# RWKV stage of a hybrid decoder step: the receptance projection moved ahead of the output products, the key projection moved to the end of the step

## The chip, the cores and the metric

The kernel runs on the 8 cores of one Trainium2 chip. Each core works on one prompt sequence of 2048 tokens (1024 channels) and on four sample sequences of one token. The cores run the same program and exchange nothing. The metric is the device time in microseconds (us) of the slowest core.

## The reference, cut to what matters

One layer: normalised input `h`, three groups of windowed attention and an RWKV-7 time mixing on the same input, a gated merge, an output projection, a feed-forward part. The change lies in the time mixing alone:

```
proj = einsum('btd,dc->btc', h, w_in)          # 1024 channels in; r, k, v of 1024 columns each,
                                               # and three narrow ones (decay, rate, gate: 64, 64, 160)
xm = pf + (shifted - pf) * mu_shift            # token shift of every projected column
r, k, v, xw, xa, xg = split_cols(xm, ...)
decay = exp(-exp(-softplus(-(w0 + tanh(xw) @ w2)) - 0.5));  a = sigmoid(a0 + xa @ a2)
gate = sigmoid(xg) @ g2
kk = normalise(k * k_k);  k = k * (1 + (a - 1) * k_a)
S_t = S_{t-1} * w_t + (S_{t-1} @ -kk_t)(kk_t * a_t)' + v_t k_t';   y_t = S_t @ r_t
out = (groupnorm(y) + bonus(r, k, v)) * gate
```

The kernel computes the recurrence in blocks of 64 tokens: Gram matrices of the scaled rows, the inverse of a unit lower triangular 64x64 matrix by repeated squaring (six rounds), and then right-hand side, solve, state and output products.

## The kernel before, in words

The program has one part per engine, each a list written out by hand in a fixed order; an engine does its list strictly in order and waits on counters of the others. Every operation adds one to the counter of its engine (`DP` TensorE, `DV` VectorE, `DA` ScalarE, `DG` GpSimd); `pe.wait_ge(*DV.to("mr", e))` makes TensorE wait until VectorE has done `mix_r(e)`. No planner is involved: the order in the lists is the schedule.

The stage is a software pipeline of steps t = -8 to 38 over 32 units. A unit e is one group of 128 channels (two heads) with 512 tokens for the projections, and one block of 128 tokens with four such groups for the recurrence (p, c). In step t TensorE projects the keys and values of unit t-1 and the receptances of unit t, inverts the triangular matrices of unit t-5, does state and outputs of unit t-6, and gate and bonus of unit t-10. So steps 0 to 4 hold projections alone, steps 5 to 31 all of it (27 steps with a projection `proj_r(t)` beside recurrence work), and from step 33 on no projection is left.

A projection (`proj`, 8 matmuls of 128x128 by 128x512, bf16) fills a bank of PSUM: `proj_r` and `proj_v` bank E0, `proj_k` bank E1. ScalarE then takes a scaled copy (`scaled_r`, `scaled_k`, `scaled_v`; tiles `tmr`, `tmk`, `tmv`), and VectorE mixes bank and copy (`mix_r`, `mix_k`, `mix_v`; tiles `rr`, `kq`, `Vf`), after which the bank is free. `low_proj` is the narrow projection of decay and rate (k = 0), gate (k = 1) and rest of the gate (k = 2); it runs in steps 0 to 15 where t%4 is 0, 1 or 2. k = 0 and 1 use bank E1, k = 2 bank E0; their mix is `low_mix` ("ml"). `proj_k(e)` waits for "ml" of its own unit where t%4 is 0 or 1, `proj_r(e)` where it is 2. `proj_k(e)` also waits for `a_rows(e-1)` ("A"), which reads bank E1 after `norm_rows(e-1)`. `proj_r(e)` also waits for "VtE" of unit e-5, a copy that ScalarE makes in the first half of the step.

The order of TensorE around the change, from the middle of step t on: L4 and NW4 (fourth squaring round; `step_L`, `step_NW`), `outputs_a(t-6)`, `norm_rows(t-1)`, `rhs(t-5, 0)`, `outputs_b(t-6)`, L5, NW5, `low_proj(t, 1 or 0)`, `proj_r(t)`, NW6, `lower(t-4)`; and then, as step t+1, `proj_k(t)`, `gram_b`, `solve`, `proj_v(t)`, `state`, NW1, L1, `rhs`, `last_tokens`, `gram_k`, `decay`, `rate`, L2, NW2.

`gram_b` writes the PSUM banks that VectorE's `evac_W(p, 5)` (tile `Wf`) reads after NW6: it waits for `DV.to("W", p-1, 5)`.

VectorE's list over the same time is `evac_W(.., 5)`, in some steps `low_half`, then `mix_r(t)`, `mask_L0`, `centre_y`, `mask_G1`, `mix_k(t)`, `half_state` (tile `M`), `var_y`, `mix_v(t)`, `bonus_v`, `mask_G2` (tile `G`), `key_scale`, `evac_W(.., 1)`. NW1 waits for `mask_G1`, NW2 for `mask_G2`, `decay` for `mix_v`. ScalarE's list has `evac_L(t-5, 5)`, `low_scaled(t, 0)`, `evac_Rh`, `low_scaled(t, 1)`, `scaled_r(t)`, `scaled_k(t)`, `evac_Uu`, `scaled_v(t)`. Neither list is touched by the change, nor are those of GpSimd and SyncE, which carry their DMAs. VectorE's `low_mix(t, 0 or 1)` stands ahead of `evac_W(.., 5)`, and `low_mix(t, 2)` behind `norm_inverse(t-1)`, which needs `norm_sum(t-1)` of TensorE.

Of the kernel before, what the change touches and what calls it, by code (L numbers as in the profile page):

```python
# [81 lines left out]
def build(tables):  # L82
# [55 lines left out]
    with ExitStack() as st:  # L138
# [848 lines left out]
        def low(u, k):  # L987
            return 0 <= u < NU // 2 and u % 4 == k
# [11 lines left out]
        def hv(hp):  # L1000
            return slice(hp * 64, (hp + 1) * 64)
# [260 lines left out]
        def D_tensor(pe):  # L1262
            def mm(out, lhsT, rhs, start=True, stop=True):
                return pe.matmul(out, lhsT=lhsT, rhs=rhs, start=start, stop=stop, skip_group_check=True)  # L1264

            def chunk_ready(e):
                cg = e // 4
                if e % 4 == 0:
                    pe.wait_ge(d_hc[cg % 2], 16 * (cg // 2 + 1))
                if e == 0:  # L1270
                    pe.wait_ge(d_ws[4], 64)
                if e // 4 == 4:
                    pe.wait_ge(d_ws[e % 4], 48)

            def proj(e, lt, bk, *key):
                cg = e // 4
                for kc in range(8):
                    ins = mm(pb[bk][0:wide(lt), :], Ws[:, kc, lt * 128:lt * 128 + wide(lt)], hc[cg % 2][:, kc, :], kc == 0, kc == 7)
                ins.then_inc(*DP.by(*key))
# [23 lines left out]
            def proj_r(e):  # L1303
                if not 0 <= e < NU:
                    return
                chunk_ready(e)
                if low(e, 2):
                    pe.wait_ge(*DV.to("ml", e))
                if e >= 5:
                    pe.wait_ge(*DA.to("VtE", e - 5))  # L1310
                elif e >= 1:
                    pe.wait_ge(*DA.to("alT", e - 1))
                proj(e, e % 4, E0, "Pr", e)

            def proj_k(e):
                if not 0 <= e < NU:
                    return
                chunk_ready(e)
                if low(e, 0):
                    pe.wait_ge(*DV.to("ml", e))  # L1320
                if low(e, 1):
                    pe.wait_ge(*DV.to("ml", e))
                if e >= 1:
                    pe.wait_ge(*DV.to("A", e - 1))
                proj(e, 4 + e % 4, E1, "Pk", e)
# [81 lines left out]
            def gram_b(p):  # L1407
                if not 0 <= p < NU:
                    return
                if p % 4 == 0:  # L1410
                    pe.wait_ge(*DV.to("A", p + 3))
                    pe.wait_ge(*DV.to("Bf", p + 3))
                    pe.wait_ge(*DG.to("R", p + 3))
                if p >= 1:
                    pe.wait_ge(*DV.to("W", p - 1, 5))
                grams(p, Bf, "G1")
# [64 lines left out]
            def powers_ready(p, k):  # L1481
                if k == 1:
                    pe.wait_ge(*DV.to("mG1", p))
                    pe.wait_ge(*DV.to("mL0", p))
                else:
                    pe.wait_ge(*DA.to("L", p, k - 1))
                    if k < 6:
                        pe.wait_ge(*DA.to("N", p, k - 1))

            def step_NW(p, k):  # L1490
                if not 0 <= p < NU:
                    return
                powers_ready(p, k)
                if k > 1:
                    pe.wait_ge(*(DG if k == 2 else DV).to("W", p, k - 2))
                if k == 1:
                    pe.wait_ge(*DV.to("mG1", p))
                    pass
                elif k == 2:
                    pe.wait_ge(*DV.to("mG2", p))  # L1500
                    pass
                elif k == 3:
                    pe.wait_ge(*DA.to("N", p, 2))
                    pe.wait_ge(*DV.to("W", p, 1))
                    pass
                elif k == 4:
                    pe.wait_ge(*DA.to("N", p, 3))
                    pe.wait_ge(*DV.to("W", p, 2))
                    pass
                elif k == 5:  # L1510
                    pe.wait_ge(*DA.to("N", p, 4))
                    pe.wait_ge(*DV.to("W", p, 3))
                    pass
                else:
                    pe.wait_ge(*DV.to("W", p, 4))
                    pass
                lo = slice(1 if k == 6 else 0, 1 if k == 1 else 2)
                for g in range(8):
                    for hp in range(2):
                        ins = mm(S01[hv(hp), g, lo, :], Lt[hv(hp), g, :], NW[hv(hp), g, lo, :] if k > 1 else G1[p % 2][hv(hp), g, lo, :])  # L1520
                ins.then_inc(*DP.by("NW", p, k))
# [38 lines left out]
            def solve(c, j):  # L1560
                if not 0 <= c < NU:
                    return
                pe.wait_ge(*DA.to("Rh", c, j))
                pe.wait_ge(*DV.to("W", c, 5))
                for a_ in range(4):
                    for hp in range(2):
                        ins = mm(pb[C0_][hv(hp), 256 + a_ * 64:256 + (a_ + 1) * 64], Wf[c % 2][hv(hp), j * 4 + a_, :], Rh[hv(hp), a_, :])
                ins.then_inc(*DP.by("sl", c, j))
# [27 lines left out]
            def outputs(c, turn):  # L1596
                cg, q, b_ = c // 4, c % 4, c % 2
                for a_ in range(4):
                    for k in range(3):
                        for hp in range(2):  # L1600
                            j = hp ^ turn
                            lhsT, rhs_ = ((AR[cg % 3][hv(hp), a_, 1, toks(q, j)], M0[2 * (c % 2) + j][hv(hp), a_, :]),
                                          (G1[b_][hv(hp), j * 4 + a_, 1, :], Uu[j][hv(hp), a_, :]),
                                          (G2[b_][hv(hp), j * 4 + a_, 1, :], Vt2[b_][hv(hp), j * 4 + a_, :]))[k]
                            ins = mm(pb[C2][hv(j), (2 * a_ + hp) * 64:(2 * a_ + hp + 1) * 64], lhsT, rhs_, k == 0, k == 2)
                return ins

            def outputs_a(c):
                if not 0 <= c < NU:
                    return  # L1610
                pe.wait_ge(*DA.to("Uu", c, 1))
                pe.wait_ge(*DV.to("Mh", c))
                if c >= 4:
                    pe.wait_ge(*DV.to("ob", c - 4))
                elif c >= 1:
                    pe.wait_ge(*DA.to("yE", c - 1))
                outputs(c, 0).then_inc(*DP.by("yA", c))
# [80 lines left out]
            pe.wait_ge(d_dc, 64)  # L1698
            pe.wait_ge(d_dcp, 64)
            for t in range(-8, NU + 7):  # L1700
                proj_k(t - 1)
                gram_b(t - 5)
                solve(t - 6, 0)
                if t == NU + 5:
                    late_bonus()
                turn_state(t - 7)
                proj_v(t - 1)
                state(t - 6, 0)
                step_NW(t - 5, 1)
                step_L(t - 5, 1)  # L1710
                bonus(t - 10)
                rhs(t - 6, 1)
                if t == NU + 5:
                    late_gate(LAST)
                last_tokens(t - 1)
                gram_k(t - 5)
                decay(t - 1)
                rate(t - 1)
                step_L(t - 5, 2)
                step_NW(t - 5, 2)  # L1720
                solve(t - 6, 1)
                turn_y(t - 10)
                turn_v(t - 5)
                turn_bk(t - 5)
                state(t - 6, 1)
                step_L(t - 5, 3)
                step_NW(t - 5, 3)
                low_proj(t, 2)
                gate(t - 10)
                norm_sum(t - 1)  # L1730
                step_L(t - 5, 4)
                step_NW(t - 5, 4)
                outputs_a(t - 6)
                norm_rows(t - 1)
                rhs(t - 5, 0)
                outputs_b(t - 6)
                if t == NU + 5:
                    for o in range(LAST + 1, NU):
                        late_gate(o)
                step_L(t - 5, 5)  # L1740
                step_NW(t - 5, 5)
                low_proj(t, 1)
                low_proj(t, 0)
                proj_r(t)
                step_NW(t - 5, 6)
                lower(t - 4)
            for o in range(LAST, NU):
# [1275 lines left out]
```

## Time and profile before

| | us |
|---|---|
| median of 3 runs | 2337.41 (2336.48 to 2563.13) |
| the profiled execution | 2339.72 |
| its span, slowest core (core 4) | 2338.2 |
| RWKV stage in it, first projection to last output product | 650.3 to 1523 |
| TensorE busy in the span | 2037.6 (87%) |
| VectorE, ScalarE, GpSimd busy | 1272.9, 982.0, 621.9 |
| granted TensorE clock, mean of core 4 | 0.938 |

"Busy" is the union of the intervals of an engine's instructions. The clock is the share of full speed that was granted to TensorE. In a row of the timeline, the bracket gives the idle time of the engine just before the row and who ended it. The rows of TensorE name output and inputs: `ps<-t_hc,t_Wr` is a projection, `ps<-t_NW,t_Lt` with 64x64 is NW6 and with 64x128 NW2 to NW5, `ps<-t_AR,t_Bf` is `gram_b`, `ps<-t_AR,t_Kf` `gram_k`, `ps<-t_G,t_Lt` NW1, `ps<-t_ident,t_dinv` `norm_rows`. Some matmuls have no record: x7 for a projection is 8.

### The profile page before, as it was taken

The page shows a single profiled execution, that of the slowest core. Times are in us where ns is not written, and L with a number is a line of the kernel's source. Part 1 is how long each engine was busy: PE and PEld are TensorE (multiplying, and loading weights), DVE is VectorE, ACT ScalarE, POOL GpSimd, SP SyncE. Part 2 cuts the span into 40 slices and gives each one's busy share as a digit, 9 for nine tenths or more (in the row PEclk, how much of TensorE's full clock was granted, in tenths as well). Part 3 has the DMA queues.
Part 4 walks back from the last instruction along what each step waited for, and adds up shares of the span by engine and source line. Part 5 has one row for each costly group of instructions (what it writes and reads, how often), then busy time and mean ns, then how long its engine had stood idle before and what let it go on. Part 6 is the DMA issues. An engine that isn't in the chain of part 4 may idle for free.

```text
span 2338.2 us, 64247 instructions; the slowest of 8 cores (2313.6 to 2338.2 us)
## 1 busy us (share of the span) xinstructions
PE 2037.6 (87%) x22997; PEld 1188.3 (51%) x23179; DVE 1272.9 (54%) x2111; ACT 982.0 (42%) x2243; POOL 621.9 (27%) x804
## 2 busy tenths in 40 slices
PE   2799999887558899999989996779999999999998
PEld 1455454443225666656656665545444455555443
DVE  3575665788546777787877875424344422222222
ACT  5466566556324656555556563311122321111111
POOL 0344232344312343443334442200101011111000
PEclk9999999999778999999989997669999999999999
DMA  9832602631120001341010007350333264553132
GB/s 233 183 113 96 125 37 59 139 117 49 51 58 24 21 15 31 41 69 32 21 30 16 18 10 126 79 102 23 109 117 82 82 109 55 58 62 45 64 113 86
DMA packets 152178, 169.69 MB, mean 73 GB/s; under 512 B 74524, under 2 KB 120220, under 8 KB 151232
## 3 DMA queue, kind: packets, MB, share of 16 engines
q1 hardware_dynamic: 66848, 122.27, 16.3%
q0 software_dynamic: 85024, 43.29, 15.0%
q8 instruction: 197, 3.23, 0.6%
q14 instruction: 109, 0.89, 0.1%
HBM read 157.95 MB, written 50.88 MB: 89 GB/s over the span
## 4 chain that ended last, share of the span: by engine, by line
PE 64%; DVE 14%; issue 9%; ACT 5%; DMA 3%; POOL 3%; DVEq 1%; SPq 0%; ACTq 0%; POOLq 0%
PE ps L1264 24%; PE ps L2753 13%; PE ps L2631 8%; PE ps L2796 7%; PE ps L477 4%; DVE t_nr L750 3%; PE ps L2616 2%; POOL t_kb L707 1%; DMA t_Axst<-x 1%; ACT t_Pq L639 1%; PE ps L2400 1%; DVE t_t2k L736 1%; DVE t_oq L787 1%; DVE t_t1k L735 1%; DMA num_scr<-t_nr 1%
## 5 line engine op out<-in xcount | busy, mean ns | idle before, releaser
L1264 PE MATMUL ps<-t_hc,t_Wr 128*128 128x512 bf16 (+1 forms) x804 | 196.5, 388 | 29.0 <-DMA t_bo<-bo 14.8
L2855 DVE TENSOR_TENSOR t_actT<-t_sgl,ps 128x410 bf16<-128x410 f32 (+1 forms) x110 | 64.1, 582 | 233.2 <-PE ps L2753 233.2
L477 PE MATMUL ps<-t_W,t_hT 128*128 128x512 bf16 x736 | 177.2, 388 | 11.7 <-issue 5.0
L2753 PE MATMUL ps<-t_hF,t_WG 128*128 128x410 bf16 (+1 forms) x880 | 170.9, 336 | 1.0 <-DMA t_WG<-w_gate 1.0
L2753 PE MATMUL ps<-t_hF,t_WU 128*128 128x410 bf16 (+1 forms) x880 | 170.9, 336 | 0.0
L639 ACT ACTIVATE t_Pq<-ps,t_nm 128x256 bf16<-128x256 f32 (+1 forms) x384 | 158.9, 442 | 22.5 <-DVE t_mx L758 14.2
L2796 PE MATMUL ps<-t_Wd,t_actT 128*128 128x512 bf16 (+1 forms) x733 | 160.7, 379 | 0.9 <-issue 0.2
L2805 ACT ACTIVATE t_sgl<-ps 128x410 f32<-128x410 f32 (+1 forms) x110 | 56.4, 513 | 239.4 <-PE ps L2753 239.4
L648 ACT COPY t_Pk<-ps 128x1024 bf16<-128x1024 bf16 (+1 forms) x96 | 82.5, 860 | 174.3 <-PE ps L526 174.3
L1264 PEld LDWEIGHTS ps<-t_hc,t_Wr 128*128 128x128 bf16 (+1 forms) x864 | 78.4, 99 | 113.4 <-issue 33.5
L1964 DVE TENSOR_TENSOR t_NW<-ps,t_NW 128x512 bf16<-128x512 f32 x128 | 88.4, 690 | 84.6 <-ACT t_NW L1900 67.5
L1264 PE MATMUL ps<-t_NW,t_Lt 64*64 64x128 bf16 (+1 forms) x2560 | 104.1, 224 | 31.6 <-issue 6.7
L2631 PE MATMUL ps<-t_hc,t_Wg 128*128 128x512 bf16 x501 | 120.5, 393 | 7.9 <-SPq L162 6.9
L1900 ACT CAST t_NW<-ps 128x512 bf16<-128x512 f32 x128 | 75.0, 586 | 122.8 <-PE ps L1264 122.7
L477 PEld LDWEIGHTS ps<-t_W,t_hT 128*128 128x128 bf16 x768 | 89.1, 123 | 72.2 <-issue 13.5
L2753 PEld LDWEIGHTS ps<-t_hF,t_WG 128*128 128x128 bf16 x880 | 85.0, 97 | 68.3 <-issue 1.4
L2753 PEld LDWEIGHTS ps<-t_hF,t_WU 128*128 128x128 bf16 x880 | 85.2, 97 | 67.9 <-issue 0.3
L2796 PEld LDWEIGHTS ps<-t_Wd,t_actT 128*128 128x128 bf16 (+1 forms) x748 | 72.5, 97 | 89.1 <-issue 0.9
L1264 PEld LDWEIGHTS ps<-t_NW,t_Lt 64*64 64x64 bf16 x2560 | 81.8, 114 | 54.5 <-issue 52.2
L707 POOL TENSOR_TENSOR t_kb<-t_t1k,t_t2k 128x512 bf16<-128x512 f32 x48 | 60.9, 1269 | 172.3 <-DVE t_t2k L736 99.5
L705 POOL TENSOR_TENSOR t_qb<-t_t1q,t_t2q 128x512 bf16<-128x512 f32 x48 | 64.4, 1342 | 158.7 <-DVE t_t2q L736 158.7
L1907 ACT CAST t_Lt<-ps 128x512 bf16<-128x512 f32 x160 | 94.7, 592 | 22.4 <-PE ps L1264 22.4
(376 smaller groups left out, 4407.2 us busy)
## 6 DMA issues: line engine op xcount, KB each, us to landing
t_hc<-hT_scr SPq DMA_DIRECT2D x12, 1024.0 KB, 6.9
kv_p<-t_kv SPq DMA_DIRECT2D x21, 512.0 KB, 2.7
num_scr<-t_nr SPq DMA_DIRECT2D x32, 264.0 KB, 3.0
t_nr<-num_scr SPq DMA_DIRECT2D x16, 528.0 KB, 4.0
t_Axst<-x SPq DMA_DIRECT2D x16, 512.0 KB, 12.6
t_Rx<-x SPq DMA_DIRECT2D x16, 512.0 KB, 5.2
x_scr<-t_Rx SPq DMA_DIRECT2D x16, 512.0 KB, 2.8
t_Yx<-x_scr SPq DMA_DIRECT2D x16, 512.0 KB, 4.5
```

What stands on the lines that cost most here:

```text
L477: ins = pe.matmul(pb[M1_ if j == 1 else M0_], lhsT=hT[:, kc, tok0:tok0 + d * 127 + 1:d], rhs=W3[k % 2][j][:, kc, :], start=(kc == 0), stop ...
L639: ins = a.activation(out=Pq[u][:, hh, c0:256], in_=pb[4 + 2 * u + hh % 2][:, hh // 2 * 256 + c0:hh // 2 * 256 + 256], func=AF.Exp, scale=0 ...
L648: a.copy(out=Pk[u][:, :, k0:2, :], in_=pbh[T0_].rearrange("p (h k q) -> p h k q", h=4, k=2)[:, :, k0:2, :]).then_inc(*BA.by("PT", b, u))
L707: p.tensor_tensor(out=kb[t % 2][:], in0=t1k[:], in1=t2k[:], op=ALU.add).then_inc(*BG.by("kb", t))
L750: v.tensor_reduce(out=row[:, 0, 520 + 4 * u:524 + 4 * u].rearrange("p (j e) -> p e j", e=2), in_=sc[:, :, :, c0:256], axis=AX.X, op=ALU.ma ...
L1264: return pe.matmul(out, lhsT=lhsT, rhs=rhs, start=start, stop=stop, skip_group_check=True)
L1900: a.copy(out=NW[:, :, 0, :], in_=S01[:, :, 0, :]).then_inc(*DA.by("N", p, k))
L1907: a.copy(out=Lt[:].rearrange("p g t -> p (g t)"), in_=S2[:, :]).then_inc(*DA.by("L", p, k))
L1964: return v.tensor_tensor(out=out, in0=in0, in1=in1, op=op)
L2631: ins = pe.matmul(pb[j], lhsT=W[:, kc, c0:c0 + 128], rhs=src[:, kc, :], start=(kc == 0), stop=(kc == nk - 1), skip_group_check=True)
L2753: ins = pe.matmul(pb[2 * (k % 2) + j][:, 0:n_], lhsT=W[f % 2][:, kc, :], rhs=hF[:, kc, hc0:hc0 + n_], start=(kc == 0), stop=(kc == 7), ski ...
L2796: ins = pe.matmul(pb[4 + 2 * (q % 2) + hf][0:nrow(i), :], lhsT=actT[:, f, i * 128:i * 128 + nrow(i)], rhs=Wd[:, f, hf * 512:(hf + 1) * 512 ...
```

## The change

Two calls move in TensorE's list, and nothing else changes. `proj_r(t)` goes from behind `low_proj` to between NW4 and `outputs_a`. `proj_k(t-1)`, at the head of the step, goes one place back as `proj_k(t)`: to where `proj_r(t)` stood, ahead of NW6 and `lower`, instead of behind them. Every call does the same matmuls with the same waits as before, on the same banks.

```diff
             for t in range(-8, NU + 7):
-                proj_k(t - 1)
                 gram_b(t - 5)
                 solve(t - 6, 0)
...
                 norm_sum(t - 1)
                 step_L(t - 5, 4)
                 step_NW(t - 5, 4)
+                proj_r(t)
                 outputs_a(t - 6)
                 norm_rows(t - 1)
                 rhs(t - 5, 0)
...
                 step_NW(t - 5, 5)
                 low_proj(t, 1)
                 low_proj(t, 0)
-                proj_r(t)
+                proj_k(t)
                 step_NW(t - 5, 6)
                 lower(t - 4)
```

## Rows read from the trace of the kernel before

**Rows 1.** The page: busy time and share of each engine, then the chain's engines.

```profile
PE 2037.6 (87%) x22997; PEld 1188.3 (51%) x23179; DVE 1272.9 (54%) x2111; ACT 982.0 (42%) x2243; POOL 621.9 (27%) x804
PE 64%; DVE 14%; issue 9%; ACT 5%; DMA 3%; POOL 3%; DVEq 1%; SPq 0%; ACTq 0%; POOLq 0%
```

**Rows 2.** Windows from NW6 to NW6: busy per engine, PEclk, DMA; steps 26, 28.

```profile
1242.37:1265.01 22.64, 20.96 (x459) 14.19 (x462) 18.91 (x33) 13.97 (x26) 9.94 (x14) 1.00 0.03 9
1287.48:1310.62 23.14, 21.98 (x459) 15.24 (x461) 18.99 (x34) 13.89 (x26) 9.94 (x14) 0.93 0.06 21
```

**Rows 3.** Timeline of PE, step 26: start us, us, what, [idle before <-releaser].

```profile
1242.37 0.44 PE L1264 MATMUL ps<-t_NW,t_Lt 64*64 64x64 bf16 x16
1242.99 1.90 PE L1264 MATMUL ps<-t_hc,t_Wr 128*128 128x512 bf16 x8
1244.82 0.63 PE L1264 MATMUL ps<-t_AR,t_Bf 64*64 64x128 bf16 x16
1245.74 1.67 PE L1264 MATMUL ps<-t_hc,t_Wr 128*128 128x512 bf16 x7 [0.16 <-DVE t_yt L2202]
1247.68 0.44 PE L1264 MATMUL ps<-t_G,t_Lt 64*64 64x64 bf16 x16
1251.53 0.64 PE L1264 MATMUL ps<-t_NW,t_Lt 64*64 64x128 bf16 x16
1259.17 0.63 PE L1264 MATMUL ps<-t_NW,t_Lt 64*64 64x128 bf16 x16
1263.41 1.67 PE L1264 MATMUL ps<-t_hc,t_Wr 128*128 128x512 bf16 x7 [0.16 <-issue]
```

**Rows 4.** Timeline of DVE beside it.

```profile
1243.06 0.69 DVE L1964 TENSOR_TENSOR t_Wf<-ps,t_NW 128x512 bf16<-128x512 f32 x1 [0.33 <-PE ps L1264]
...
1246.78 0.74 DVE L1973 SCALAR_TENSOR_TENSOR t_kq<-ps,t_omm_c,t_tmk 128x512 f32<-128x512 f32 x1
1247.96 0.42 DVE L1964 TENSOR_TENSOR t_M<-ps,t_Mst 128x256 bf16<-128x256 f32 x1 [0.44 <-PE ps L1264]
...
1250.15 1.22 DVE L1964 TENSOR_TENSOR t_G<-ps,t_maskG 128x1024 bf16<-128x1024 f32 x1
```

**Rows 5.** Timeline around NW6 of step 35, no projections: NW6, then `gram_b`.

```profile
1484.05 0.44 PE L1264 MATMUL ps<-t_NW,t_Lt 64*64 64x64 bf16 x16 [1.12 <-ACT t_Rh L1868]
...
1485.57 0.82 PE L1264 MATMUL ps<-t_AR,t_Bf 64*64 64x128 bf16 x16 [0.76 <-DVE t_Wf L1964]
```

**Rows 6.** Timeline of DVE, beginning of step 10 (two mixes without idle).

```profile
846.75 0.73 DVE L1973 SCALAR_TENSOR_TENSOR t_kq<-ps,t_omm_c,t_tmk 128x512 f32<-128x512 f32 x1
847.40 0.41 DVE L1964 TENSOR_TENSOR t_M<-ps,t_Mst 128x256 bf16<-128x256 f32 x1
```

**Rows 7.** Timeline of PE, step 14: `last_tokens`; later `low_proj(14, 2)` and the gate.

```profile
950.92 0.76 PE L1264 MATMUL ps<-t_Wr 128*128 128x8 bf16 x24
...
959.57 1.90 PE L1264 MATMUL ps<-t_hc,t_Wr 128*32 128x512 bf16 x8
961.39 1.13 PE L1264 MATMUL ps<-t_xg,t_g2a 128*128 128x512 f32 x2
```

**Rows 8.** Timeline of step 12: `low_proj` and `proj_r` together, then copy and mix.

```profile
914.19 3.40 PE L1264 MATMUL ps<-t_hc,t_Wr 128*128 128x512 bf16 x15 [0.16 <-issue]
915.96 0.69 ACT L1755 ACTIVATE t_tml<-ps,t_mu_c 128x512 f32<-128x512 f32 x1 [1.20 <-PE ps L1264]
916.82 0.75 DVE L1973 SCALAR_TENSOR_TENSOR t_lw<-ps,t_omm_c,t_tml 128x512 f32<-128x512 f32 x1 [0.59 <-ACT t_tml L1755]
```

**Rows 9.** Timeline of step 14: NW4 and `low_mix(14, 2)`.

```profile
965.04 0.63 PE L1264 MATMUL ps<-t_NW,t_Lt 64*64 64x128 bf16 x16
965.31 0.74 DVE L1973 SCALAR_TENSOR_TENSOR t_xh<-ps,t_omm_c,t_tml 32x512 f32<-32x512 f32 x1
```

**Rows 10.** Timeline of PE, start-up: `norm_rows` of steps 1 and 3, `proj_r(2)`.

```profile
666.47 1.98 PE L1264 MATMUL ps<-t_ident,t_dinv 128*64 128x128 f32 x16 [3.49 <-DVE t_dinv L2092]
...
688.63 3.40 PE L1264 MATMUL ps<-t_hc,t_Wr 128*128 128x512 bf16 x15 [0.88 <-DVE t_xh L1973]
...
701.86 1.98 PE L1264 MATMUL ps<-t_ident,t_dinv 128*64 128x128 f32 x16 [2.88 <-DVE t_dinv L2092]
```

## The prediction

> **What bounds the kernel now.** I read the page's first and fourth parts, then one step of the stage by windows, then that step's timeline on TensorE and on VectorE. The page says that TensorE is busy for 87% of the span and holds 64% of the chain that ends last; VectorE is next with 54% and 14% [rows 1]. A step of the RWKV stage, from one NW6 to the next, takes 22.64 us, of which TensorE works 20.96 and VectorE 18.91 [rows 2]. The rest of TensorE's time is made of short pauses of 0.16 and the like between groups [rows 3]. So TensorE's list is the bound, and since the change neither adds nor removes a matmul, a step can only become shorter where an idle pause is filled, and becomes longer where a new one opens. The question is what each projection covers in its old place and in its new one.
>
> What the old `proj_k` covers: after NW6 (1242.37) VectorE must read the bank (`Wf`, 1243.06 to 1243.75) before `gram_b` may write it. TensorE spends that time on `proj_k` (from 1242.99) and comes to `gram_b` at 1244.82, with nothing left to wait for [rows 3, 4]. Where no projection stands there, in step 35, `gram_b` starts 1.52 us after NW6 with an idle of 0.76 put down to `Wf` [rows 5].
>
> **The change part by part.**
>
> 1. *`proj_r` ahead of `outputs_a`.* No pause of TensorE between NW4 and the old `proj_r` is long enough to take a projection: from NW4 at 1259.17 to `proj_r` at 1263.41 lie 4.24 us [rows 3], and they hold the output products, `norm_rows`, `rhs`, L5 and NW5 back to back. Its own price is that of another projection put into the stream, 961.39 - 959.57 = 1.82 us [rows 7]. Bounds: nothing, if the stretch waits for ScalarE and VectorE anyway (rival A), and 3.6, if all 8 matmuls run at half clock. I take 1.8, as the rows show the stretch full: 27 x 1.8 = +48.6 us. Behind it everything down to NW5 comes 1.8 later, VectorE's and ScalarE's work on it too, and in the same order. Its result is used no sooner: `scaled_r` stays behind `evac_L(.., 5)` on ScalarE, and `mix_r` behind `evac_W(.., 5)` on VectorE. No DMA is issued by TensorE, and no queue of SyncE or GpSimd is passed; the loads of the next chunk of `hc` are two or more steps ahead.
>
> 2. *`proj_k` in the place of `proj_r`.* Between NW5 and NW6 stands one projection as before, so the ScalarE and VectorE copies that NW6 needs are still covered: 0.
>
> 3. *No projection between `lower` and `gram_b`.* `gram_b` comes at NW6 + 1.52 [rows 5] instead of + 2.45 (1244.82 - 1242.37) [rows 3]. That is 0.93 earlier, of 1.66 taken out; 0.73 is a new wait for `evac_W(.., 5)`, with `solve`, `proj_v` and `state` queued behind it. What is late next is VectorE, whose list is nearly gapless from `Wf` on. Its `half_state` waited 0.44 for TensorE and started at 1247.96 [rows 4]; without a wait it follows `mix_k` by 847.40 - 846.75 = 0.65 [rows 6], and `mask_G1` before it can start 0.12 sooner, so it starts at 1246.78 - 0.12 + 0.65 = 1247.31. VectorE gains 0.65 and no more, and `mask_G2` (1250.15, 1.22 long, end 1251.37) holds NW2 (1251.53) already now [rows 3, 4]. So a plain step gets back 0.64, and NW2 comes 8.52 behind NW6 instead of 1251.53 - 1242.37 = 9.16. Four kinds of steps:
>    - 13 plain steps: 0.64 each, 8.3.
>    - 6 steps with `last_tokens` (steps 15, 16, 29 to 32) and nothing of the next two kinds: TensorE has 0.76 more to do ahead of `gram_k` [rows 7], VectorE is not late, and most of the 0.93 comes through: 0.85 each, 5.1.
>    - 3 steps in which `low_half` lengthens VectorE's list (after steps 8, 12 and 20): 0.45 each, 1.4.
>    - 5 steps after 9, 13, 16, 17 and 21 in which VectorE runs without idle already, as in step 10 [rows 6]: 0.1 each, 0.5.
>
>    Together -15.3 us. Bounds: 0, and 27 x 0.93 = -25.
>
> 4. *`proj_k` right behind `low_proj`.* Both write bank E1, so `proj_k` must wait for copy and mix of `low_proj`. In step 12 the 15 recorded matmuls are `low_proj` and the old `proj_r`; `low_proj` ends at about 915.9, its copy starts at 915.96, its mix ends at 916.82 + 0.75 = 917.57 [rows 8]. In the old order `proj_r` and NW6 filled that; now TensorE stands for 917.65 - 915.9 = 1.75 us, and NW6 behind it. Steps 5, 8, 9, 12, 13: 5 x 1.75 = +8.8 us. Bounds: 0 and 10.
>
> 5. *`proj_r` behind `low_proj(t, 2)`.* It must wait for the mix into `xh`, which ends at 965.31 + 0.74 = 966.05; NW4 starts at 965.04 and is off the array some 0.5 later [rows 9]. A wait of 0.5 in steps 6, 10 and 14, with `outputs_a` queued behind it: +1.3 us.
>
> 6. *Steps 0 to 4, projections alone.* `proj_r` of steps 1, 3 and 4 falls into the wait of `norm_rows` for VectorE, of 3.49 and 2.88 us [rows 10], and costs nothing there: -1.8 each. In steps 0, 1 and 4 `proj_k` waits 1.75 behind `low_proj` as in 4, which takes back the gain of two and adds 1.6 in step 0. In step 2 `proj_r` waits for `xh` (ready 688.6), and now `norm_rows(1)` is queued behind it: +1.4. Sum +1.5; bounds -4 and +5.
>
> Sum: 48.6 - 15.3 + 8.8 + 1.3 + 1.5 = +44.9 us on the profiled execution's 2339.7 (span 2338.2 and 1.5 around it), 2384.6. The median of the runs shown lies 2.3 lower, so I forecast 2382, a ratio of 1.019.
>
> **The clock.** Step 26 had the full clock (2.4 GHz) and took 22.64; step 28 had 0.93 of it, that is, a short stretch at 1.2 GHz, and took 23.14 [rows 2]. About 15 of the 27 steps are like step 28. I take their number and price as unchanged, though the new order changes both stretches of small matmuls. The Trainium skill, "TensorE: Matmul & The Clock Gate", section "A second HAM failure mode: psum-queue depth-cycling", says that short idles between groups of matmuls can make the clock go back and forth, and that it is the throughput that suffers. By that rule, with a new wait of 0.73 in every step, the time would end above my sum; it is rival B.
>
> **The rivals.**
>
> A. *Not slower: the inserted `proj_r` is free.* Place: between NW4 and L5. If the chain NW4, ScalarE's copies, `evac_W(.., 3)`, NW5 set the time there, the projection would fill a wait. It decides from the point where that chain is longer than TensorE's own 4.24 us. For it: the busy time of matmuls is modelled. Against it: the stretch has no pause near 1.8 us; all idle of the step is 22.64 - 20.96 = 1.7 [rows 2]. Then 1. falls away: 2382 - 48.6 = 2333. Chance 0.09.
>
> B. *Clock worse.* At 0.93 a step of 23.14 loses 1.6 us of clock, of which only 0.5 reaches the step [rows 2], because small products stand there. If the wide matmuls of `proj_r` take that place, 1.0 more is paid in 15 steps: +15, 2397. For it: the waits that this change adds. Chance 0.17.
>
> C. *Clock better or waits partly hidden.* `proj_r` cuts the long stretch of small products in two; if it keeps the full clock in the 15 steps, -0.5 x 15, and with half of 4. hidden behind `evac_W(.., 4)`, -4: 2370. Chance 0.18.
>
> D. *The change does not do what it says:* the receptances are ready earlier, but nobody takes them earlier. This is part of the forecast; a gain from it (an earlier `mix_r`) would need another order on VectorE.
>
> **How the numbers follow.** Forecast 0.54 (its own range 2372 to 2392), A 0.09, B 0.17, C 0.18, others 0.02. The predicted time is the forecast's. The range leaves out A and the far end of B: 2358 to 2402. A difference of under 2%, 47 us, is what a measurement here can barely tell from none; the line is at 2384, just above my forecast. Slower by over 2%: B, and 0.4 of the forecast, 0.39. Within 2%: the rest of it, C and A, 0.59. Faster: 0.02.
>
> **What would show it.** In the trace of the changed kernel: `gram_b` at NW6 + 1.5 with an idle of 0.7 to 0.8 put down to `Wf` (3); a plain step of about 23.8 us at full clock against 22.64 (1 and 3); an idle of 1.7 before `proj_k` in steps 8, 9, 12 and 13, put down to VectorE's `lw` or `xg` (4); one of 0.5 before `proj_r` in steps 10 and 14, by `xh` (5); `norm_rows` of steps 1 and 3 with an idle of some 1.7 or less (6). The forecast is wrong if the pause before NW5 shows that the stretch from NW4 to NW5 grew by much less than 1.8 us, if NW2 comes earlier against NW6 than 8.5, or if the share of clock in steps 5 to 31 moves by more than 0.03.

## The result, and the profile after

The changed kernel takes 1.0187 times the time of the kernel before, with a 95% interval of 1.013 to 1.0243. On the median of 2337.41 us that is 2381 us, and the forecast was 2382. (The plain medians shown beside the ratio, 2436.9 and 2348.26 us, also hold executions in which one half of the chip ran at a lower clock; the ratio leaves those out.) The interval lies on the slow side of 1 and on both sides of 1.02.

In the profiled execution the medians of the two dies are 2374.9 and 2375.1 us, against 2330.0 and 2332.5 before: +44.9 and +42.6. Core 4, whose rows stand ahead of the prediction, went from 2338.2 to 2376.3; the slowest core is now core 1. The last line below is the page's, and answers to [rows 1]:

```profile
core 1: 2397.4 us, clock 0.936
...
die 0 (median of its cores): 2374.9 us, clock 0.945
die 1 (median of its cores): 2375.1 us, clock 0.948
...
PE 2091.9 (87%) x23179; PEld 1181.2 (49%) x23179; DVE 1265.8 (53%) x2111; ACT 981.0 (41%) x2243; POOL 608.3 (25%) x804
```

TensorE is still the bound, with the same share of a longer span. Its busy time seems to have grown by 54 us, but the kernel before has 182 matmuls without a record (22997 of 23179), and busy time counts a matmul that waits inside a group, so this is not where the 44 us are read. They are read in the steps.

**Where the time went.** The same cut through all 8 cores, mean in us: from the first projection to NW6 of step 5, 99 before and 111 after (ranges 98.2 to 100.2, and 105.4 to 115.5); the 26 steps from there to NW6 of step 31, 634 and 670 (628.5 to 640.0, and 661.3 to 680.9). So +12 up to step 5, where the prediction's terms add up to 5 (1.5 of the start-up, and 1.8 + 1.75 of step 5), and +36 behind it, where they add up to 40. The whole program is 46.5 longer in the mean of the 8 cores, so the rest of it is some 2 shorter. That the total was met to a microsecond is luck: these misses have opposite signs.

The 26 steps cut at the starts of NW6, NW2, NW4 and NW5, summed, mean of the 8 cores, whatever their clock:

| stretch | change, us | in the prediction |
|---|---|---|
| NW6 to NW2 | -17.2 | -15.3 (for 27 steps) |
| NW2 to NW4 | -2.5 | 0 |
| NW4 to NW5 | +47.6 | 26 x 1.8 + 1.3 = 48.1 |
| NW5 to NW6 | +8.4 | 4 x 1.75 = 7.0 |

So each of the four stretches moved as its term said, with the term's size met within 3 us.

Steps 26 and 28 by windows, the counterpart of [rows 2], on core 1:

```profile
1303.95:1327.56 23.61, 21.69 (x464) 14.16 (x463) 18.66 (x33) 13.94 (x26) 9.15 (x14) 1.00 0.03 9
1357.15:1380.48 23.33, 21.57 (x463) 14.13 (x463) 18.45 (x33) 13.88 (x26) 9.14 (x14) 1.00 0.07 20
```

Step 26, at full clock in both, grew by 0.97 us; the forecast of a plain step was 23.8. Step 28, which had 0.93 of the clock on core 4 before, has all of it here and takes 0.19 more than there. Step 26 on TensorE, the counterpart of [rows 3] (start, duration, idle before the row and who ended it):

```profile
1303.95 0.44 PE L1264 MATMUL ps<-t_NW,t_Lt 64*64 64x64 bf16 x16
...
1305.48 0.64 PE L1264 MATMUL ps<-t_AR,t_Bf 64*64 64x128 bf16 x16 [0.83 <-DVE t_Wf L1964]
...
1308.68 0.44 PE L1264 MATMUL ps<-t_G,t_Lt 64*64 64x64 bf16 x16 [0.24 <-issue]
...
1310.33 0.64 PE L1264 MATMUL ps<-t_AR,t_Kf 64*64 64x128 bf16 x16
...
1312.52 0.63 PE L1264 MATMUL ps<-t_NW,t_Lt 64*64 64x128 bf16 x16
...
1320.06 0.64 PE L1264 MATMUL ps<-t_NW,t_Lt 64*64 64x128 bf16 x16
1320.63 1.90 PE L1264 MATMUL ps<-t_hc,t_Wr 128*128 128x512 bf16 x8
...
1325.16 0.64 PE L1264 MATMUL ps<-t_NW,t_Lt 64*64 64x128 bf16 x16 [0.17 <-DVE t_AR L1964]
1325.72 1.90 PE L1264 MATMUL ps<-t_hc,t_Wr 128*128 128x512 bf16 x8
1327.56 0.44 PE L1264 MATMUL ps<-t_NW,t_Lt 64*64 64x64 bf16 x16
```

and VectorE beside it, the counterpart of [rows 4]:

```profile
1304.64 0.69 DVE L1964 TENSOR_TENSOR t_Wf<-ps,t_NW 128x512 bf16<-128x512 f32 x1
...
1307.10 1.22 DVE L1964 TENSOR_TENSOR t_G<-ps,t_maskG 128x1024 bf16<-128x1024 f32 x1
...
1308.90 0.42 DVE L1964 TENSOR_TENSOR t_M<-ps,t_Mst 128x256 bf16<-128x256 f32 x1
...
1311.14 1.23 DVE L1964 TENSOR_TENSOR t_G<-ps,t_maskG 128x1024 bf16<-128x1024 f32 x1
```

Read from the top. `gram_b` comes at NW6 + 1.53 with an idle of 0.83 put down to `Wf`: the new wait that the text named, where `proj_k` used to lie. NW1 comes at NW6 + 4.73 (5.31 before [rows 3]), NW2 at + 8.57 (9.16 before). The projection behind NW4 has no idle in front of it, and from NW4 to NW5 lie 5.10 us. In step 26 of the kernel before, NW5 started 3.44 behind NW4 (1259.17 [rows 3]):

```profile
1262.61 0.64 PE L1264 MATMUL ps<-t_NW,t_Lt 64*64 64x128 bf16 x16 [0.36 <-issue]
```

So in this step the insertion costs 1.66, and the new order gives back 0.59. The projection itself takes 1.83 (1320.63 to 1322.46); a part of it went into the idle ahead of NW5, 0.36 before and 0.17 now. Step 26 is the mildest of the steps in this: over steps 15 to 31, on the cores that had the full clock there, NW4 to NW5 took 3.1 to 3.4 before and takes 5.0 to 5.2 now, and the median step grew by 1.90.

### The profile page after: what moved, and what is told of

Read it like the earlier page. It is cut to its first block, busy times and chain, and to the rows that moved or that the text cites. A ratio compares the mean times of both kernels' runs of the same rounds, so it can differ in the third digit from the quotient of the medians.

```text
span 2397.4 us, 64429 instructions; the slowest of 8 cores (2362.4 to 2397.4 us)
## 1 busy us (share of the span) xinstructions
PE 2091.9 (87%) x23179; PEld 1181.2 (49%) x23179; DVE 1265.8 (53%) x2111; ACT 981.0 (41%) x2243; POOL 608.3 (25%) x804
## 4 chain that ended last, share of the span: by engine, by line
PE 65%; DVE 15%; issue 8%; ACT 4%; DMA 3%; POOL 3%; DVEq 1%; SPq 0%; ACTq 0%; POOLq 0%
PE ps L1264 25%; PE ps L2753 13%; PE ps L2631 8%; PE ps L2796 7%; PE ps L477 5%; DVE t_nr L750 3%; PE ps L2616 2%; POOL t_kb L707 2%; ACT t_Pq L639 1%; DMA t_Axst<-x 1%; DVE t_t2k L736 1%; DVE t_Wf L1964 1%; PE ps L2400 1%; DVE t_oq L787 1%; DVE t_t1k L735 1%
## 5 line engine op out<-in xcount | busy, mean ns | idle before, releaser
L1264 PE MATMUL ps<-t_hc,t_Wr 128*128 128x512 bf16 (+1 forms) x864 | 240.3, 429 | 44.4 <-DMA t_bo<-bo 15.8
L477 PE MATMUL ps<-t_W,t_hT 128*128 128x512 bf16 x768 | 192.6, 401 | 5.3 <-ACT t_Vr L675 2.1
L1264 PEld LDWEIGHTS ps<-t_hc,t_Wr 128*128 128x128 bf16 (+1 forms) x864 | 84.0, 106 | 157.8 <-issue 91.2
```

What stands on the lines that cost most here:

```text
L477: ins = pe.matmul(pb[M1_ if j == 1 else M0_], lhsT=hT[:, kc, tok0:tok0 + d * 127 + 1:d], rhs=W3[k % 2][j][:, kc, :], start=(kc == 0), stop ...
```

## The experiments

All figures are ratios to the kernel before, measured beside each run on the same chip, where its own median was 2345.1, 2349.7 and 2345.1 us; 0.001 is 2.3 us. The bracket is the 95% interval. `k_head(e)` says whether `proj_k(e)` stands at the head of the next step (old place), `r_early(e)` whether `proj_r(e)` stands ahead of `outputs_a` (new place); where they are false, `proj_r(t)` and then `proj_k(t)` stand behind `low_proj`, ahead of NW6.

**1. `e1_k_moved_alone`: only `proj_k` leaves the head of the step.**

```diff
-                proj_k(t - 1)
                 gram_b(t - 5)
...
                 proj_r(t)
+                proj_k(t)
                 step_NW(t - 5, 6)
```

> proj_r stays in its old place, proj_k(t) follows it ahead of NW6 (no projection between lower and gram_b). My account: two projections stand between NW5 and NW6 (+1.7 us a step there), gram_b waits for the Wf copy of VectorE (NW6 + 1.5) and NW2 comes at NW6 + 8.5 instead of 9.2, so a plain step gets 1.0 to 1.1 longer; in the steps with low_proj(t, 0 or 1), proj_r covers the copy and mix of low_proj, so no wait before proj_k; steps 0 to 4 as before. Sum +26 to +32 us, ratio 1.011 to 1.014. Rival (the cost of the change is the insertion ahead of the output products, not the open place before gram_b): 0 to +8 us, ratio under 1.004.

Measured: 1.0125 [1.0093, 1.0156], +29 us. TensorE around NW6:

```profile
1313.16 3.63 PE L1264 MATMUL ps<-t_hc,t_Wr 128*128 128x512 bf16 x16
1316.72 0.44 PE L1264 MATMUL ps<-t_NW,t_Lt 64*64 64x64 bf16 x16
...
1318.25 0.63 PE L1264 MATMUL ps<-t_AR,t_Bf 64*64 64x128 bf16 x16 [0.83 <-DVE t_Wf L1976]
```

Both projections stand in one piece ahead of NW6, and `gram_b` waits 0.83 for `Wf`, to the hundredth as in the changed kernel. In a plain step NW5 to NW6 takes 4.12 us instead of 2.40, and NW2 comes 0.6 earlier against NW6: 27 steps at 1.72 - 0.6 would be 30. So 29 of the 44 us are paid as soon as `proj_k` leaves the place where it covers the copy and stands in the full stretch, with `proj_r` where it always was; the other 15 come with the new place of `proj_r`, in the start-up and in the steps with a narrow projection (runs 3 and 4).

**2. `e2_r_moved_alone`: only `proj_r` goes ahead of the outputs.**

```diff
                 step_NW(t - 5, 4)
+                proj_r(t)
                 outputs_a(t - 6)
...
-                proj_r(t)
                 step_NW(t - 5, 6)
```

> proj_r(t) ahead of outputs_a, proj_k stays at the head of the step, so nothing but low_proj stands between NW5 and NW6. My account: NW6 now waits for ScalarE's copy after NW5 and VectorE's evac_W(4), about 1.2 us, so a plain step grows by 1.7 - 0.5 = 1.2 us; gram_b does not wait; in the five steps with low_proj(t, 0 or 1) it covers NW6 and only some 1 us is paid, before proj_k; steps 0 to 4 as in the changed kernel (+10 by its trace). Sum +38 to +46 us, ratio 1.016 to 1.020. Rival (the cost lies in moving proj_k alone, an early proj_r is free): +0 to +10 us.

Measured: 1.0185 [1.016, 1.021], +43 us.

```profile
1329.27 0.63 PE L1264 MATMUL ps<-t_NW,t_Lt 64*64 64x128 bf16 x16 [0.17 <-DVE t_AR L1976]
1331.26 0.44 PE L1264 MATMUL ps<-t_NW,t_Lt 64*64 64x64 bf16 x16 [1.36 <-DVE t_NW L1976]
...
1330.33 0.68 DVE L1976 TENSOR_TENSOR t_NW<-ps,t_NW 128x512 bf16<-128x512 f32 x1
```

Without a projection between NW5 and NW6, TensorE stands 1.36 us for VectorE's copy of NW5, which starts at 1330.33 and is 0.68 long. It confirms step 2 of the prediction from the other side: the change puts `proj_k` there and so pays nothing. It also settles rival A: NW4 to NW5 is 51 us longer here over the 26 steps (mean of 8 cores; 48 in the changed kernel), so a projection put into the place ahead of the outputs is not free.

**3. `e3_low_steps_old_order`: the changed order only where the step has no narrow projection.**

```diff
             def r_early(e):
-                return True
+                return not (low(e, 0) or low(e, 1) or low(e, 2))
```

In the other steps `proj_r` and then `proj_k` stand behind `low_proj`.

> As the changed kernel, but in the steps with any low_proj (t from 0 to 14 with t%4 of 0, 1, 2) proj_r stays behind low_proj, with proj_k behind it. My account: the waits of proj_k and proj_r for the mix of low_proj vanish, and with them 5 x 1.75 and 3 x 0.5 in steps 5 to 14 and most of what steps 0 to 4 lost: steps 6 to 31 about 8 us shorter and steps 0 to 5 about 11 us shorter than in the changed kernel, sum against before +24 to +30 us, ratio 1.010 to 1.013. Rival (these waits are covered, the loss of the early steps is the clock's): as the changed kernel, +40 to +46, ratio 1.017 to 1.020.

Measured: 1.013 [1.0101, 1.0158], +30 us, 13 less than the change. In steps 8, 9, 12 and 13 the changed kernel needs 28.1, 28.4, 28.5 and 30.3 us (mean of 8 cores) and this one 26.2, 25.9, 27.8 and 28.8: 6.6 us together, against 7.0 in the sum (4 x 1.75). From the first projection to NW6 of step 5 it needs 101 us, 10 less than the changed kernel, and the other 22 steps are 3 longer. What is waited for is seen in the changed kernel, at the `proj_k` of step 12, right behind `low_proj`, and at the `proj_r` of step 14:

```profile
961.44 1.89 PE L1264 MATMUL ps<-t_hc,t_Wr 128*128 128x512 bf16 x8 [1.96 <-DVE t_lw L1973]
...
1014.70 3.43 PE L1264 MATMUL ps<-t_hc,t_Wr 128*128 128x512 bf16 x8 [0.60 <-DVE t_xh L1973]
```

**4. `e4_startup_alone`: the changed order in steps 0 to 4, the old one from step 5.**

```diff
             def k_head(e):
-                return False
+                return e >= 5
             def r_early(e):
-                return True
+                return e < 5
```

> The changed order in steps below 5, the old one from step 5 on. By the sum of the prediction +1.5 us (ratio 1.0006). By the trace of the changed kernel, in which the stretch from the first projection to the first gram_b took 10.7 us longer on core 4, +9 to +12 us (ratio 1.004 to 1.005), with step 2 the largest part (some 6 us).

Measured: 1.0035 [1.0011, 1.0059], +8 us where the prediction's sixth term had 1.5 and its upper bound was 5. The rows of the changed kernel's start-up on core 4 show why; [rows 10] is the same stretch before:

```profile
677.14 5.30 PE L1264 MATMUL ps<-t_hc,t_Wr 128*128 128x512 bf16 x16 [1.97 <-DVE t_xg L1973]
...
693.98 3.19 PE L1264 MATMUL ps<-t_hc,t_Wr 128*128 128x512 bf16 x7 [1.99 <-DVE t_xh L1973]
697.10 1.96 PE L1264 MATMUL ps<-t_ident,t_dinv 128*64 128x128 f32 x16
700.09 1.89 PE L1264 MATMUL ps<-t_hc,t_Wr 128*128 128x512 bf16 x8 [1.02 <-DVE t_AR L1964]
...
712.19 1.09 PE L1264 MATMUL ps<-t_ident,t_dinv 128*64 128x128 f32 x16 [1.69 <-DVE t_dinv L2092]
715.28 5.42 PE L1264 MATMUL ps<-t_hc,t_Wr 128*128 128x512 bf16 x16 [1.99 <-DVE t_AR L1964]
```

From the first projection to the first `gram_b` core 4 needs 89.3 us instead of 78.6 (mean of the 8 cores: 86.8 instead of 79.5). There are two kinds of new idle in front of projections: behind the narrow projection (`xg`, `xh`: 1.97 and 1.99), and in steps 2 and 3 behind `norm_rows`, where `proj_k` waits for `a_rows` (`AR`: 1.02 and 1.99) because both use bank E1. The second kind was not in the sum. The old `proj_r` had lain over it; in its new place it lies ahead of `norm_rows` instead and fills that wait, as predicted (712.19: 1.69 left). The gain was there and was handed back one instruction later. The worst step is step 2 (+6.7 us, 1.4 predicted). A part of that is the clock. The step by windows, from one `decay` to the next, before and changed:

```profile
680.67:696.08 15.41, 10.47 (x59) 5.18 (x61) 9.48 (x16) 5.96 (x10) 4.63 (x10) 1.00 0.01 2
...
684.29:706.42 22.13, 15.57 (x60) 7.26 (x61) 9.44 (x16) 5.95 (x10) 4.60 (x10) 0.69 0.00 1
```

Before, all 8 cores had the full clock here and needed 15.4 us; in the changed kernel they had 0.69 to 0.91 of it and need 19.8 to 22.1. `proj_r` waits 1.99 for `xh` and then runs 7 recorded matmuls in 3.19 and `norm_rows` in 1.96, where 1.67 and 1.09 are what they take in the faster rows of the same start-up. Even the core with 0.91 of the clock needs 4.4 more than before, so waits are the larger part, and 2.4 or more of core 4's 6.7 go with the clock. Why the clock falls there was not tested.

**5 and 6. `e5_changed_centre_early` and `e6_before_centre_early`: VectorE's `centre_y` ahead of the copy `Wf`,** in the changed kernel and in the kernel before.

```diff
                 mean_y(t - 6)
+                centre_y(t - 6)
                 low_mix(t, 0)
...
                 mask_L0(t - 4)
-                centre_y(t - 6)
                 mask_G1(t - 4)
```

> The changed kernel with centre_y of VectorE moved from between mask_L0 and mask_G1 to behind mean_y, ahead of evac_W(.., 5). My account (VectorE's list from Wf to mask_G2 holds NW2 in the changed order): with 0.6 us less on that list, mask_G2 and NW2 come 0.3 to 0.6 us sooner against NW6 (8.0 to 8.2 instead of 8.57 in a plain step), and the kernel is 8 to 14 us faster than the changed one, ratio to the kernel before 1.013 to 1.016. Rival (TensorE and ScalarE hold NW2): NW2 stays at 8.5, ratio 1.017 to 1.020.

Measured: 1.034 [1.03, 1.0379]. A miss, and on the wrong side of the change itself.

> The kernel before with the same move of centre_y. My account: there TensorE's own list sets the time, VectorE waits 0.44 for it in front of half_state; only the five or so steps in which VectorE runs without idle get shorter, by 0.2 to 0.4: 0 to -3 us, ratio 0.998 to 1.000. Rival (VectorE's list holds the kernel before too): -8 to -14 us, ratio 0.994 to 0.997.

Measured: 1.0004 [0.9977, 1.0032], as expected. The changed kernel with the move (TensorE, VectorE, GpSimd around NW6):

```profile
1365.47 0.44 PE L1264 MATMUL ps<-t_NW,t_Lt 64*64 64x64 bf16 x16
...
1368.35 0.63 PE L1264 MATMUL ps<-t_AR,t_Bf 64*64 64x128 bf16 x16 [2.19 <-DVE t_Wf L1976]
...
1366.07 1.54 DVE L2214 SCALAR_TENSOR_TENSOR t_yt<-t_ym,t_yt 128x512 f32<-128x512 f32 x1
1367.53 0.68 DVE L1976 TENSOR_TENSOR t_Wf<-ps,t_NW 128x512 bf16<-128x512 f32 x1
...
1365.79 1.27 POOL L1108 TENSOR_TENSOR t_Kf<-t_kf,t_dec 128x512 bf16<-128x512 f32 x1
```

and the kernel before with the same move:

```profile
1314.29 0.44 PE L1264 MATMUL ps<-t_NW,t_Lt 64*64 64x64 bf16 x16
1314.91 1.90 PE L1264 MATMUL ps<-t_hc,t_Wr 128*128 128x512 bf16 x8
1316.74 0.63 PE L1264 MATMUL ps<-t_AR,t_Bf 64*64 64x128 bf16 x16
...
1315.00 0.69 DVE L2214 SCALAR_TENSOR_TENSOR t_yt<-t_ym,t_yt 128x512 f32<-128x512 f32 x1
1315.61 0.68 DVE L1976 TENSOR_TENSOR t_Wf<-ps,t_NW 128x512 bf16<-128x512 f32 x1
...
1315.69 1.26 POOL L1108 TENSOR_TENSOR t_Kf<-t_kf,t_dec 128x512 bf16<-128x512 f32 x1
```

The expectation took what is put ahead of `Wf` as hidden. In the kernel before it is: `Wf` comes late (NW6 + 1.32), but `gram_b` still starts at NW6 + 2.45 without idle, because `proj_k` lies over it. In the changed order nothing does: `Wf` starts at NW6 + 2.06 instead of + 0.69, `gram_b` waits 2.19 instead of 0.83, and in the steps like this one NW2 comes 1.0 later against NW6 than in the changed kernel (median of the steps with the full clock up to NW2). So the failed expectation became the clearest pair of the study.

It also shows a link that I had not followed. `centre_y` starts at NW6 + 0.6 to 0.7 in both runs, but takes 1.54 us in the one and 0.69 in the other: in the changed order GpSimd's `Kf` is already running. `Kf` stands in GpSimd's list behind the carry of `tmr`, which needs ScalarE's `scaled_r`, which needs `proj_r`. The kernel before, step 26, ScalarE and GpSimd:

```profile
1242.54 0.69 ACT L1755 ACTIVATE t_tmr<-ps,t_mu_c 128x512 f32<-128x512 f32 x1 [0.92 <-PE ps L1264]
...
1243.72 1.27 POOL L1108 TENSOR_TENSOR t_Kf<-t_kf,t_dec 128x512 bf16<-128x512 f32 x1
```

and the changed kernel:

```profile
1303.08 0.71 ACT L1755 ACTIVATE t_tmr<-ps,t_mu_c 128x512 f32<-128x512 f32 x1
...
1304.28 1.26 POOL L1108 TENSOR_TENSOR t_Kf<-t_kf,t_dec 128x512 bf16<-128x512 f32 x1
```

Against NW6, `scaled_r` went from + 0.17 to - 0.87, and `Kf` from + 1.35 to + 0.33. In the changed kernel itself that harms nothing: all 32 `centre_y` of core 1 take 0.67 to 0.69 there.

**7. `e7_r_behind_outputs`: the changed kernel with `proj_r` one place later, behind `outputs_b`.**

```diff
-                proj_r(t)
                 outputs_a(t - 6)
...
                 outputs_b(t - 6)
+                proj_r(t)
```

> The changed kernel with proj_r(t) behind outputs_b, ahead of L5, instead of ahead of outputs_a, so that outputs, norm_rows and rhs are not late. My account: what costs is a projection more in a full stretch, wherever it stands between NW4 and L5, so steps 11 to 31 as in the changed kernel; no wait for xh in steps 2, 6, 10 and 14, and in steps 0 to 4 the projection covers a_rows: 3 to 8 us less than the changed kernel, ratio to the kernel before 1.015 to 1.017. Rival (it is the lateness of the output products and of norm_rows that costs): half or less of the cost is left, ratio 1.003 to 1.010.

Measured: 1.0202 [1.0152, 1.0252]. Above what was expected, if the interval just reaches it: 3 to 8 us less than the changed kernel were expected, from the waits for `xh` and `a_rows`. Up to NW6 of step 5 it is 3 us shorter (108.0 and 111.2, mean of 8 cores), but the 26 steps take 670.8 us, with 670 in the changed kernel, and the ratio's interval is too wide to show 3 us. The rival, that what costs is the later place of the output products and `norm_rows`, expected 1.003 to 1.010 and falls. In a plain step NW4 to NW5 takes 5.0 to 5.1 here as in the changed kernel: what `proj_r` costs there does not depend on where in the full stretch it stands.

**8 and 9. `e8_changed_var_late` and `e9_before_var_late`: VectorE's `var_y` behind `mask_G2`,** to test whether VectorE's list holds NW2.

```diff
-                var_y(t - 6)
                 mix_v(t)
                 bonus_v(t - 9)
                 mask_G2(t - 4)
+                var_y(t - 6)
```

> The changed kernel with var_y of VectorE moved from behind half_state to behind mask_G2. My account (in the changed order VectorE's list from Wf to mask_G2 holds NW2): mask_G2 ends 0.6 earlier, NW2 comes at NW6 + 8.2 to 8.3 instead of 8.57 and is then held by TensorE, so a plain step gets 0.25 to 0.35 shorter: 5 to 8 us less than the changed kernel, ratio to the kernel before 1.015 to 1.017. Rival (something else holds NW2): NW2 stays at 8.57, ratio 1.018 to 1.020.

Measured: 1.0358 [1.034, 1.0376]. A miss.

> The kernel before with the same move of var_y. My account: NW2 is held there by mask_G2 and TensorE within 0.15 us of each other (9.01 and 9.16 behind NW6), so it moves by 0 to 0.2: 0 to -4 us, ratio 0.998 to 1.000. Rival (VectorE holds the kernel before as well): -8 to -14 us, ratio 0.994 to 0.997.

Measured: 1.0148 [1.0105, 1.019]. A miss as well, and by the same 1.5 to 1.7%. Both kernels pay it in the steps with t%4 = 2, where `turn_y` is queued on TensorE right behind NW2: it needs GpSimd's `scale_y`, and that needs `var_y`. A row of the kernel before with the move:

```profile
1282.53 0.63 PE L1649 MATMUL ps<-t_ident,t_yt 128*128 128x128 f32 x4 [3.43 <-POOL t_tmk L1012]
```

I had followed `var_y` on VectorE only and not through GpSimd. In the other steps the runs answer the question, with another answer than mine. The changed kernel with the move, TensorE and then VectorE:

```profile
1374.33 0.44 PE L1264 MATMUL ps<-t_NW,t_Lt 64*64 64x64 bf16 x16
...
1379.06 0.44 PE L1264 MATMUL ps<-t_G,t_Lt 64*64 64x64 bf16 x16 [0.24 <-issue]
...
1380.72 0.64 PE L1264 MATMUL ps<-t_AR,t_Kf 64*64 64x128 bf16 x16
...
1382.95 0.64 PE L1264 MATMUL ps<-t_NW,t_Lt 64*64 64x128 bf16 x16
...
1377.48 1.22 DVE L1976 TENSOR_TENSOR t_G<-ps,t_maskG 128x1024 bf16<-128x1024 f32 x1
...
1381.53 1.22 DVE L1976 TENSOR_TENSOR t_G<-ps,t_maskG 128x1024 bf16<-128x1024 f32 x1 [0.42 <-PE ps L1264]
```

0.68 us of work is gone from in front of `mask_G2`, and NW2 still comes at NW6 + 8.62. `mask_G2` now waits 0.42 for `gram_k`, which starts at NW6 + 6.39 (6.38 in the changed kernel), because NW1 starts at NW6 + 4.73 in both, 0.36 behind the end of `mask_G1` (1377.48 + 1.22 = 1378.70; 1379.06). That distance is the same in 187 of the 198 steps of the changed kernel, over its 8 cores, that had the full clock up to NW2, so it is `mask_G1` that holds NW1.

## Why the prediction was right or wrong, point by point

**Step 1, the insertion, +48.6: right.** NW4 to NW5 grew by 47.6 over the 26 steps, where the sum had 46.8 and, for the waits of its step 5, 1.3. At full clock it is 1.90 in the median step, 1.66 in step 26. Its side remark, that the result is used no sooner, holds for `mix_r` (NW6 + 1.30 in step 26, right behind `Wf`), but not for `scaled_r` and what follows it on GpSimd, which come 1.0 earlier; no time came of it. Next to nothing of it is swallowed by a wait (0.19 in step 26), so rival A has fallen, by these rows and by run 2.

**Step 2, `proj_k` where `proj_r` stood, 0: right.** NW6 follows `proj_k` without idle in the row at 1327.56, and run 2 shows the 1.36 us that it covers.

**Step 3, no projection ahead of `gram_b`, -15.3: the amount stands for plain steps, the named holder does not.** Predicted NW6 + 1.52 and a wait of 0.73 for `gram_b`, `half_state` at NW6 + 4.94, NW2 at NW6 + 8.52; measured 1.53, 0.83, 4.95 and 8.57. A plain step gets back 0.6 instead of 0.64. What failed is the sentence that VectorE gains 0.65 and no more, because `half_state` behind `mix_k` holds the rest of its list. Run 8 took 0.68 out of that list and NW2 did not move: NW1 waits for `mask_G1`, then TensorE's own list from NW1 to `gram_k` is in the way, and `mask_G2` waits for that. I had not looked at NW1. Two chains end within a tenth of a microsecond of each other here, so the number came out right, by luck, with only one of them in view. The four kinds of steps do not stand either. On the cores with the full clock up to NW2, the steps with `last_tokens` give back 0.6 to 0.7 (but for step 31, 1.6), not 0.85; the three with `low_half` 0.54, 0.21 and 0.21, not 0.45; and the five in which VectorE was to leave nearly nothing (0.1) give 0.5 to 1.05. The sum, 17.2 in 26 steps, is near 15.3 because these errors cancel.

**Step 4, `proj_k` behind `low_proj`, +8.8: right in kind, a little too small.** The wait is 1.96 to 1.97 in steps 8, 9, 12 and 13, not 1.75: I had counted from the end of the mix to a nearly immediate start of TensorE. NW5 to NW6 takes 6.24 at full clock in these steps instead of 4.12. Run 3 fills the wait with `proj_r`, so it can save no more than a projection a step, and finds 6.6 us in four.

**Step 5, `proj_r` behind `low_proj(t, 2)`, +1.3: right for the wait** (0.60 by `xh` in step 14, 0.5 predicted; three waits of 0.5 are 1.5, not 1.3).

**Step 6, the start-up, +1.5 with bounds -4 and +5: wrong.** It measured +8.2 [2.6, 13.8] in run 4, and +10.7 on core 4 of the changed kernel, 7.3 in the mean of the 8 cores. Its parts (1.6 in step 0, 1.4 in step 2, -1.8 in step 3, nothing in steps 1 and 4) add up to 1.2, not 1.5. On core 4 they measure +2.8, +1.5, +6.7, -0.7 and +0.4, from step 0 to step 4. Step 2 is the largest miss: a wait for `a_rows` that was not in the sum (1.02), and a clock that fell from 1.00 to 0.69. In step 3 I credited `proj_r` with the wait that it fills ahead of `norm_rows`, and forgot the wait for `a_rows` that it had filled behind it (1.99).

By the runs alone, without the cut through the steps, the sum is: 29 us for taking `proj_k` out of its place in 27 steps (run 1; 33.3 in the prediction as 48.6 - 15.3), 8 for the start-up (run 4; 1.5), and the 7 that are left of 44 for the steps with narrow projections (10.1). With intervals of about 6 us on each, the last is known only as "some us"; run 3's four steps agree with it. The total of 44.9 was met by an excess of 7 and a shortage of 7. A part of the excess is the clock, which was better in run 1 as well.

**The clock, and rivals B and C.** On the 8 cores, the steps from 6 to 31 that had the full clock throughout are 94 of 208 before and 132 of 208 after, and the mean granted clock of these steps went from 0.952 to 0.970. In the same stretch the clock fell 125 times before and 84 times after. The forecast took the number and the price of such steps as unchanged. The number went the way of rival C, fewer; the price went the way of rival B, dearer. First, the price itself: the 0.5 a step was read from steps 26 and 28, which are two different steps. Step 28 of the kernel before had the full clock on core 1:

```profile
1289.19:1311.18 21.99, 21.30 (x462) 14.05 (x462) 18.60 (x33) 13.90 (x26) 9.95 (x14) 1.00 0.07 22
```

against 23.14 at 0.93 on core 4 [rows 2]: 1.15, not 0.5 (and core 1 of the changed kernel, 23.33 at full clock, is 1.34 above it, the step's real growth). The same comparison, a step that lost 1.7 us of clock against the same step at full clock on other cores, gives a median of 1.1 us before (90 cases) and 1.65 in the changed kernel (35 cases): a fall is rarer now and dearer. In all, the clock gave back some 5 us a core in the 26 steps at most, by an estimate: fitted over all steps and cores, 0.82 us were paid for each of the 32 us of clock that a core lost before, and 0.96 for each of the 22 in the changed kernel. That the wide projection now stands where the clock falls would explain the price, and was not tested.

By the section of the Trainium skill that the prediction cites ("TensorE: Matmul & The Clock Gate", "A second HAM failure mode: psum-queue depth-cycling") the new idle of 0.83 in each step should have made the clock go back and forth more often; this trace disagrees, with an idle added in each step and 84 falls instead of 125. Why it falls less often was not tested either. Rival C's guess, that the wide projection now cuts the stretch of small products, is not needed for it: in run 1, where nothing is cut, 118 of 208 steps have the full clock, at a mean of 0.968. In the start-up the clock went the other way (step 2, run 4). The other half of C, waits of step 4 hidden, did not happen: NW5 to NW6 grew by 2.1 us in each of those steps.

**Rival D, that nobody takes the receptances earlier,** is borne out as far as the time goes: VectorE's `mix_r` still stands behind `Wf`, ScalarE and GpSimd do take them 1.0 earlier, and no run found a gain from it.

## What to carry to other kernels

In an in-order list, a group of matmuls that is needed by nobody soon is also the cover of the wait behind it; before moving one, read what starts the instant it ends, at both ends of the move, and ask for the wait *behind* the next instruction too, as the start-up shows. Moving equal work from a covering place into a full stretch costs its whole length less what the next two waits give back (here 1.9 less 0.6). When a neighbour's instruction is moved to test a theory, follow its result through every engine: `var_y` looked free on VectorE and held TensorE for 3.4 us by way of GpSimd.

## What the runs showed of the hardware that was not expected

**An operation of VectorE with both inputs in SBUF and one of GpSimd exclude each other.** In run 5 (its core 5), in the 17 steps in which `Kf` had begun first, `centre_y` took 1.38 to 1.57 us instead of 0.69, and ended some 0.55 behind the end of `Kf`; in 4 others `centre_y` had begun first, kept its 0.69, and `Kf` took 1.62 to 1.71 instead of 1.26. In run 6 `Kf` starts as `centre_y` ends (1315.69), and both are short. The Trainium skill, "GPSIMD Engine Reference", section "Key points", says that GpSimd shares its SBUF interfaces with VectorE, whose operations with two SBUF inputs contend for them; these rows agree, and show that the later one waits for the earlier rather than both slowing. Operations of VectorE with one input in PSUM are not touched: in the changed kernel, on core 1, `Wf` takes 0.69 in 17 steps and `mix_r` 0.74 in 19 with `Kf` already running, as without it. Run 5 is 36 us slower than the changed kernel (1.034 against 1.0187), 31 of them in the 26 steps. Of these, 20 lie between NW6 and NW2: NW2 comes 1.0 later in the slow steps, 17 on each core, and 0.25 later in the others, where `centre_y` only stands ahead of `Wf`. Most of the rest goes with the clock: 64 of 208 steps had it in full, against 132.

**From VectorE to a waiting matmul.** In step 26 of the changed kernel `Wf` ends at 1305.33 and `gram_b` starts at 1305.48, 0.15 later; NW1 starts 0.36 behind the end of `mask_G1` (1308.32 and 1308.68). In step 12, 0.25 lie between the end of the mix (961.19) and `proj_k` (961.44), where the prediction had 0.08: most of why that wait came out at 1.96 instead of 1.75. For `gram_b` it is no reason, as its start was forecast to 0.01 us: there 1.66 was taken for what leaves the place, where the trace gives 0.93 + 0.83 = 1.76.
